# Expert blocks of a mixture-of-experts layer: one fixed block per expert, and shared half blocks for the rest

**Profile.** The page is one execution under the profiler, slowest core; times in us unless marked ns, Lnnn a source line. Parts: engine busy times, 40 slices in busy tenths (PEclk is TensorE's granted clock), DMA queues, the critical chain, the costliest instruction groups (busy, mean ns, idle before and its releaser), DMA issues.

```text
span 1282.0 us, 18826 instructions
## 1 busy us (share of the span) xinstructions
PE 1108.9 (86%) x7740; PEld 615.4 (48%) x7740; DVE 627.5 (49%) x1054; ACT 389.9 (30%) x748; POOL 123.5 (10%) x95
## 2 busy tenths in 40 slices
PE   7999999999998888878999999973699999999500
PEld 4444444444446677657764445553344444444200
DVE  2130592550006978687987877226032332232297
ACT  0000210300004655655565556220121221211043
POOL 0111001000001010100100101010100000000174
PEclk9999989999999999899999999985799999999855
DMA  7281101001100000000026000003779999999362
GB/s 235 85 333 33 33 18 48 1 0 33 49 1 2 3 3 3 2 2 3 3 97 234 33 17 17 34 18 113 268 277 342 346 366 353 330 352 331 129 237 110
DMA packets 79715, 156.88 MB, mean 122 GB/s; under 512 B 8171, under 2 KB 33036, under 8 KB 79628
## 3 DMA queue, kind: packets, MB, share of 16 engines
q1 hardware_dynamic: 73868, 134.67, 29.8%
q0 software_dynamic: 5760, 20.97, 4.6%
HBM read 126.01 MB, written 29.62 MB: 121 GB/s over the span
## 4 chain that ended last, share of the span: by engine, by line
PE 68%; DVE 23%; ACT 3%; DMA 2%; issue 2%; POOL 0%; SPq 0%; POOLq 0%; DVEq 0%; ACTq 0%
PE pb L1350 23%; PE pb L1614 13%; PE pb L1560 8%; PE pb L1426 5%; PE pb L1345 4%; DVE mixT L1284 3%; PE pb L1320 3%; DVE arena L1078 3%; PE pz L1320 2%; PE pz L1499 2%; DVE arena L1309 2%; DVE arena L1074 1%; PE pz L1483 1%; PE pb L1528 1%; DVE arena L1080 1%
## 5 line engine op out<-in xcount | busy, mean ns | idle before, releaser
L1350 PE MATMUL pb<-arena 128*128 128x512 f32 x672 | 292.7, 597 | 1.8 <-DVE arena L923 1.8
L1350 PEld LDWEIGHTS pb<-arena 128*128 128x128 f32 x672 | 128.1, 191 | 163.3 <-issue 162.1
L1426 PE MATMUL pb<-arena 64*64 64x64 f32 x2944 | 110.0, 224 | 16.3 <-DVE arena L1035 7.0
L1560 PE MATMUL pb<-mid,mixT 128*128 128x512 f32 x256 | 118.3, 596 | 0.9 <-DMA mid<-in_w_out 0.9
L1614 PE MATMUL pb<-mid,mixT 128*128 128x512 f32 x256 | 116.0, 607 | 2.8 <-issue 2.7
L1426 PEld LDWEIGHTS pb<-arena 64*64 64x64 f32 x2944 | 97.9, 138 | 36.0 <-DVE arena L1035 10.5
L1282 DVE TENSOR_SCALAR mixT<-mixT 128x256 f32<-128x256 f32 x24 | 7.1, 294 | 212.1 <-ACT mixT L864 212.1
L1614 PEld LDWEIGHTS pb<-mid,mixT 128*128 128x128 f32 x256 | 48.6, 195 | 59.6 <-issue 59.5
L698 ACT ACTIVATE mid<-pb 128x512 f32<-128x512 f32 x26 | 15.5, 597 | 185.8 <-PE pb L1350 185.8
L1320 PE MATMUL pb<-cst,arena 128*128 128x128 f32 x352 | 60.5, 288 | 9.6 <-POOL arena L648 6.7
L1560 PEld LDWEIGHTS pb<-mid,mixT 128*128 128x128 f32 x256 | 45.3, 190 | 44.5 <-issue 43.7
(11 more groups left out here) (235 smaller groups left out, 1505.7 us busy)
## 6 DMA issues: line engine op xcount, KB each, us to landing
mid<-in_moe_w_in SPq DMA_DIRECT2D x16, 2048.0 KB, 11.3
mid<-in_moe_w_down SPq DMA_DIRECT2D x16, 1024.0 KB, 13.3
vt<-in_moe_w_in SPq DMA_DIRECT2D x8, 2048.0 KB, 11.4
y_d<-mixT SPq DMA_DIRECT2D x24, 512.0 KB, 4.2
arena<-in_w_in SPq DMA_DIRECT2D x21, 512.0 KB, 4.1
qk<-in_moe_w_down SPq DMA_DIRECT2D x8, 1024.0 KB, 13.4
y_d<-vt SPq DMA_DIRECT2D x1, 7680.0 KB, 23.6
arena<-in_x SPq DMA_DIRECT2D x8, 512.0 KB, 6.5
```

The source lines that it names most:

```text
L1350: last = MM(o, wring[:, t % 4, k, :], xT[:, k, half * 512:(half + 1) * 512], start=k == 0, stop=k == KD - 1)
L1426: mm = MM(o[hs, q, :], lhs, rhs, start=first, stop=final)
L1560: last = MM(bank[6 + c], mixT[:, k, i * P:(i + 1) * P], wout[k][:, c * 512:(c + 1) * 512], start=n == 0, stop=n == 7)
```

**Old kernel.**

- median of 3 runs: 1285.04 us (1282.41 to 1287.17)
- profiled execution, its own time: 1283.83 us
- its span: 1282.0 us
- TensorE (PE) busy: 1108.9 us, 86%
- VectorE (DVE) / ScalarE (ACT) busy: 627.5 us, 49% / 389.9 us, 30%
- bytes moved, mean rate: 156.88 MB, 122 GB/s
- chain that ended last, by engine: PE 68%, DVE 23%, ACT 3%, DMA 2%
- expert blocks that ran (stores of `y_d` from a block): 24
- loads of expert weights: 24 of 2048 KB, 24 of 1024 KB

**Reference program.**

```python
def grouped_moe(x, router_w, router_b, w_in, w_down):
    affinity = jax.nn.sigmoid((xf @ router_w).astype(jnp.float32))
    select = affinity + router_b.astype(jnp.float32)
    grouped = select.reshape(-1, N_EXPERT_GROUPS, EXPERTS_PER_GROUP)
    group_score = lax.top_k(grouped, TOP_K)[0].sum(-1)
    best_group = jnp.argmax(group_score, axis=-1)
    ...
    _, idx = lax.top_k(jnp.where(in_group, select, -jnp.inf), TOP_K)
    gate = jnp.take_along_axis(affinity, idx, axis=1)
    gate = gate / gate.sum(-1, keepdims=True)
    combine = (jax.nn.one_hot(idx, N_EXPERTS, dtype=jnp.float32) * gate[..., None]).sum(1)
    for e in range(N_EXPERTS):
        gu = xf @ w_in[e]                                        # w_in[e]: 1024 x 512
        h = jax.nn.silu(gu[:, :D_EXPERT]) * gu[:, D_EXPERT:]
        out = out + combine[:, e:e + 1] * (h @ w_down[e])        # w_down[e]: 256 x 1024
```

**Modification.**

- Each expert has one fixed block of 128 rows, block e for expert e. Rows over 128 go to half blocks of 64 rows; two of them, which may be of different experts, share one block of 128. `used` now counts half blocks.
- A shared block needs the weights of both halves (two loads) and multiplies each half of its rows by its own weights, into its own half of the output's partitions.
- Five places for weights in place of three. Loads 0 and 1 are issued from the sixth tile of the output projection on, load 2 when the projection is done, load 3 and half of load 4 when the router's products are done.
- Weights are read with `(p k)` in place of `(k p)`: a partition's 8 rows of the up weights (2 of the down weights) are neighbours in DRAM. The turns take strided columns to match.
- Two tables of the sort (`place_hot`, `blk_hot`) move to `mixT`.

```diff
-BLOCKS = NE + (2 * T - NE) // P
+NH = 28
+BLOCKS = NE + NH // 2
+WS = 5
...
-        weu = [mid[:, i * 6144:i * 6144 + 4096].rearrange("p (k n) -> p k n", k=KD) for i in (1, 0)] + [vt[:, :, :]]
-        wed = [mid[:, i * 6144 + 4096:(i + 1) * 6144].rearrange("p (k n) -> p k n", k=2) for i in (1, 0)] + [qk[:, 4:6, :]]
+        place_hot = mixT[:, 4:6, :].rearrange("p a (i c) -> p a i c", c=P)
+        blk_hot = mixT[:, 6, 0:2 * NT * NBP].rearrange("p (s i b) -> p s i b", s=2, i=NT)
+        spans = [region(10240, 6144), mid[:, 6144:12288], mid[:, 0:6144]]
+        whole = [vt[:, :, :]] + [w[:, 0:4096].rearrange("p (k n) -> p k n", k=KD) for w in spans]
+        weu = [[(0, KD, w)] for w in whole]
+        weu += [[(lo, lo + 4, qk[:, j:j + 2, :].rearrange("p a (c n) -> p (a c) n", n=512)) for lo, j in ((0, 6), (4, 0))]]
+        wed = [qk[:, 4:6, :]] + [w[:, 4096:].rearrange("p (k n) -> p k n", k=2) for w in spans] + [region(8192, 2, T)]
...
         def when_used(eng, used, b):
-            return eng.If(used > b) if b >= NE else nullcontext()
+            return eng.If(used > 2 * (b - NE))
+        def loads_of(b):
+            return [b] if b < NE else [2 * b - NE, 2 * b - NE + 1]
+        def block_of(load):
+            return load if load < NE else (load + NE) // 2
...
+            def load_up(load, e):
+                if load >= WS:
+                    sp.wait_ge(S["up_done"], block_of(load - WS) + 1)
+                for lo, hi, part in weu[load % WS]:
+                    rows = moe_w_in[0, bass.ds(e, 1), :, :].rearrange("o (p k) n -> p (o k) n", p=P)[:, lo:hi, :]
+                    sp.dma_start(part, rows).then_inc(we_in[load % WS], 16)
...
             for i in range(NT):
                 sp.wait_ge(S["x1_ready"], i + 1)
                 sp.dma_start(x1_d[i * P:(i + 1) * P, :], x1[:, i, :]).then_inc(S["x1_st"], 16)
+                if i == NT - 3:
+                    sp.wait_ge(S["da_z"], NI)
+                    sp.wait_ge(S["at_evac"], NI // 2)
+                    for e in range(2):
+                        load_up(e, e)
+                        load_down(e, e)
+                if i == NT - 2:
+                    sp.wait_ge(S["op_done"], 2 * NT)
+                    load_up(2, 2)
+                    load_down(2, 2)
+            sp.wait_ge(S["rl_done"], NT)
+            load_up(3, 3)
+            load_down(3, 3)
+            load_up(4, 4)
             sp.wait_ge(S["ids_ready"], 1)
-            used = used_blocks(sp)
             for i in range(2):
                 sp.wait_ge(xg_in[i], 16)
-            for b in range(1, BLOCKS):
+            load_down(4, 4)
+            for load in range(WS, NE):
+                load_up(load, load)
+                load_down(load, load)
+                store_y(load - WS)
+            used = used_blocks(sp)
+            for b in range(NE, BLOCKS):
+                for done in {NE: [NE - 5, NE - 4], NE + 1: [NE - 3, NE - 2]}.get(b, [b - 3]):
+                    with when_used(sp, used, done) if done >= NE else nullcontext():
+                        store_y(done)
                 with when_used(sp, used, b):
-                    e = sp.value_load(ids[0:1, b:b + 1], min_val=0, max_val=NE - 1)
-                    load_up(b, e)
-                    load_down(b, e)
-                if b >= 2:
-                    with when_used(sp, used, b - 2):
-                        store_y(b - 2)
+                    for load in loads_of(b):
+                        e = sp.value_load(ids[0:1, load - NE:load - NE + 1], min_val=0, max_val=NE - 1)
+                        load_up(load, e)
+                        load_down(load, e)
...
-                    last = turn(bank[k // 4][:, (k % 4) * P:(k % 4 + 1) * P], xg[b % 2][:, k * P:(k + 1) * P])
+                    last = turn(bank[k // 4][:, (k % 4) * P:(k % 4 + 1) * P], xg[b % 2][:, k:D:KD])
...
             def up(b):
...
-                pe.wait_ge(we_in[b % 3], 16 * (b // 3 + 1))
+                loads = loads_of(b)
+                for load in loads:
+                    pe.wait_ge(we_in[load % WS], 16 * len(weu[load % WS]) * (load // WS + 1))
...
+                w = P // len(loads)
                 for k in range(KD):
-                    last = MM(bank[4 + b % 2], xgT[b % 2][:, k, :], weu[b % 3][:, k, :], start=k == 0, stop=k == KD - 1)
+                    for h, load in enumerate(loads):
+                        rows = slice(h * w, (h + 1) * w)
+                        last = MM(bank[4 + b % 2][rows, :], xgT[b % 2][:, k, rows], up_rows(load, k), start=k == 0, stop=k == KD - 1)
...
             def down(b):
...
+                w = P // len(loads)
                 for c in range(2):
                     for k in range(2):
-                        last = MM(bank[2 + c], hTb[b % 2][:, k, :], wed[b % 3][:, k, c * 512:(c + 1) * 512], start=k == 0, stop=k == 1)
+                        for h, load in enumerate(loads):
+                            rows = slice(h * w, (h + 1) * w)
+                            last = MM(bank[2 + c][rows, :], hTb[b % 2][:, k, rows], wed[load % WS][:, k, c * 512:(c + 1) * 512], start=k == 0, stop=k == 1)
```

More of the change, by code:

```diff
@@ L94, in constants @@
     hot[BUCKETS, d < 0] = NEG
-    s = np.zeros((P, 64), np.float32)
+    s = np.zeros((P, 72), np.float32)
     s[:, 0:NBP] = np.arange(NBP)
@@ L98, in constants @@
     s[32:, 32] = -1.0
+    s[:, 40:56] = np.arange(NE) * P + 1
+    s[:, 56:56 + NH // 2] = P + CH * np.arange(NH // 2)
     s[:, 33], s[:, 34], s[:, 35] = 64e-5, 1e-5, 1.0
@@ L122, in layer_kernel @@
         cst = sb("cst", [P, NCST, P])
-        small = sb("small", [P, 64])
+        small = sb("small", [P, 72])
         tok = sb("tok", [P, NT], I32)
@@ L182, in layer_kernel @@
         t5_in = sem("t5_in")
-        wd_in = [sem(f"wd_in{i}") for i in range(3)]
-        we_in = [sem(f"we_in{i}") for i in range(3)]
+        wd_in = [sem(f"wd_in{i}") for i in range(WS)]
+        we_in = [sem(f"we_in{i}") for i in range(WS)]
         xg_in = [sem(f"xg_in{i}") for i in range(2)]
@@ L473, in layer_kernel, with up_rows @@
         rl = region(9440, NT, NE)
-        place_hot = region(10240, 2 * NT, P).rearrange("p (s i) c -> p s i c", s=2)
-        blk_hot = region(12288, 2 * NT, NBP).rearrange("p (s i) b -> p s i b", s=2)
-        weu = [mid[:, i * 6144:i * 6144 + 4096].rearrange("p (k n) -> p k n", k=KD) for i in (1, 0)] + [vt[:, :, :]]
-        wed = [mid[:, i * 6144 + 4096:(i + 1) * 6144].rearrange("p (k n) -> p k n", k=2) for i in (1, 0)] + [qk[:, 4:6, :]]
+        place_hot = mixT[:, 4:6, :].rearrange("p a (i c) -> p a i c", c=P)
[5 more added lines that the diff above has]
+        wed = [qk[:, 4:6, :]] + [w[:, 4096:].rearrange("p (k n) -> p k n", k=2) for w in spans] + [region(8192, 2, T)]
+        def up_rows(load, k):
+            lo, _, part = weu[load % WS][k // 4 if load % WS == WS - 1 else 0]
+            return part[:, k - lo, :]
         xg = [mixT[:, i, :] for i in range(2)]
@@ L491, in used_blocks @@
         def used_blocks(eng):
-            return eng.value_load(ids[0:1, NBP - 1:NBP], min_val=NE, max_val=BLOCKS)
+            return eng.value_load(ids[0:1, NBP - 1:NBP], min_val=0, max_val=NH)
         def when_used(eng, used, b):
-            return eng.If(used > b) if b >= NE else nullcontext()
+            return eng.If(used > 2 * (b - NE))
[3 more added lines that the diff above has]
+            return load if load < NE else (load + NE) // 2
         def sum_bufs(i):
@@ L578, in _, with load_down, store_y @@
                     sp.dma_start(gb[:, 2 * l + n, :], g[0, l, :].partition_broadcast(P)).then_inc(S["gb_in"], 16)
+            def load_up(load, e):
[4 more added lines that the diff above has]
+                    sp.dma_start(part, rows).then_inc(we_in[load % WS], 16)
+            def load_down(load, e):
+                if load >= WS:
+                    sp.wait_ge(S["down_done"], block_of(load - WS) + 1)
+                sp.dma_start(wed[load % WS], moe_w_down[0, bass.ds(e, 1), :, :].rearrange("o (p k) n -> p (o k) n", p=P)).then_inc(wd_in[load % WS], 16)
+            def store_y(b):
+                sp.wait_ge(S["y_ev"], 2 * (b + 1))
+                sp.dma_start(y_d[b * P:(b + 1) * P, :], yb[b % 2]).then_inc(y_st[b % 2], 16)
             for i in range(NT):
@@ L581, in _ @@
                 sp.dma_start(x1_d[i * P:(i + 1) * P, :], x1[:, i, :]).then_inc(S["x1_st"], 16)
[L583 to L591, removed]
@@ L593, in store_y @@
-            def store_y(b):
-                sp.wait_ge(S["y_ev"], 2 * (b + 1))
-                sp.dma_start(y_d[b * P:(b + 1) * P, :], yb[b % 2]).then_inc(y_st[b % 2], 16)
-            sp.wait_ge(S["op_done"], 2 * NT)
-            load_up(0, 0)
-            load_down(0, 0)
+                if i == NT - 3:
[4 more added lines that the diff above has]
+                        load_down(e, e)
@@ L612, in _ @@
-            for b in (BLOCKS - 2, BLOCKS - 1):
+            load_down(4, 4)
[8 more added lines that the diff above has]
```

(102 more changed lines are left out.)

**Effect.** New time over old: 0.977, so faster.

The changed kernel takes 1254.9 us (median of 4 runs, 1251.43 to 1258.11), the kernel before 1284.55 us (median of 4 runs): a ratio of 0.977, 95% interval 0.9742 to 0.9798. That is 30 us less, where 42 were forecast. The profiled execution has a span of 1256.1 us.

The account below looks back on a forecast made before the run. TensorE was taken to set the expert stage's pace, with DMA as full. The terms were 1285 - 43 - 2 + 5 = 1245 us, and longer runs giving back a little made it 1243, range 1232 to 1262 us.

Parts of the forecast that it names:

- 20 blocks run: Expert stage: eight extra blocks most likely become eight half blocks in pairs, 20 blocks in place of 24, loads staying at 24.
- priced at 12.5 us: Shared blocks on TensorE: two 64-column halves overlap, as in attention's value products, so a pair takes 12.5 us.
- 43 and 2 us: Expert stage: 43 us less TensorE time with 20 blocks for 24; one or two microseconds less in first waits for weights.
- one clean period of 11.68 us: Expert stage on TensorE: each full block takes 11.68 us, so 24 blocks before the change take 280 us.
- some 5 us: End of the expert stage: the last pair of half blocks may wait some 5 us for its weights.
- 18 us for two loads: Shared blocks on DMA: a pair uses two loads of weights per period, which take 18 us.
- One or two microseconds: Before the first expert block: one or two microseconds go with the first waits for weights.
- a little: Weight reads in the expert stage: longer runs may give back a little, taking the sum from 1245 to 1243 us.
- 350 GB/s: DMA in the expert stage: 19 loads and 20 blocks of rows, about 80 MB, take 229 us at 350 GB/s.

**Why the prediction was right in direction and 12 us too low.**

The forecast was 1243 us, in a range of 1232 to 1262; 1254.9 was measured, against 1284.55 before. The direction and its main cause were right. The time came as near as it did partly by luck, since two terms were missed in opposite directions.

- **How many blocks run.** From 24 blocks before, it was concluded that about half of the experts lie above 128 rows, so that 20 blocks run and the loads stay at 24. The trace after shows exactly 20 blocks and 24 loads. That each of the eight extra blocks would fit into one half block of 64 rows was only likely; no row of the trace before showed it.
- **The half blocks overlap.** A shared block was priced at 12.5 us against 11.68 for a full one, from attention's products of 64 columns of weights that ran at 134 ns where 215 was the full price. It takes 11.8 to 12.1 us where the loads of its weights are cut small. In the changed kernel its up products run in 7.0 us; issued one half after the other they take 12.2 us. The Trainium skill's page "TensorE: Matmul & The Clock Gate", Part 3, The mechanism, says that products in different tiles of the array run at the same time; this trace agrees, with starts 0.01 us apart.
- **What the blocks are worth.** This is the main cause of the gain: with the rows over 128 put back into full blocks, and all else of the change kept, the kernel took 1279.4 us against 1286.6 before. So of 30 us the half blocks bring about 24.5 (1279.4 - 1254.9). TensorE set the pace at 11.7 us a block, and four blocks are gone; four periods are 47 us, and waits for weights take back about half.
- **The gain without waits was forecast too small.** The forecast's terms for it were 43 and 2 us. With the loads of the shared blocks cut to a fraction, and all work of TensorE kept, the kernel took 1231.6 us, 54.8 less than the kernel before in the same rounds (1286.4). The forecast had taken one clean period of 11.68 us for all 24 blocks; their mean was 12.03, which is about 8 us over the stage, and the shared blocks were cheaper than 12.5 us each.
- **What the weights cost: the step that failed.** The prediction compared the bytes of the whole stage with TensorE's time and allowed "some 5 us" of waiting for the last pair of half blocks. The transfers for the shared blocks cost about 23.3 us: it is 1254.9 us with them, and 1231.6 with these loads cut to a fraction. TensorE's three waits for them are 16.5 us of it. The sum over the stage hid that the need is uneven. A fixed block uses one load in 11.8 us, a shared one two. By the forecast's own 18 us for two loads, four shared blocks of 11.9 us fall 24 us behind (an estimate), less what lies ready in the five places. From 1060 to 1080 us, just ahead of the shared blocks, DMA fell to 0.47 and 0.27 busy because no load was issued, so its spare time there was lost, and then 8 loads of 3.15 MB were wanted in four periods.
- **The order of issue, which was not looked at.** About 10.5 of the 23.3 us came from the program of SyncE: two stores stand ahead of two loads and wait for results that don't exist yet, so the first load for a shared block was issued 29 us after its place was free. With each load ahead of the store DMA was 0.97 busy from 1060 to 1080 us, and the kernel took 1244.4 us. One wait of 6.8 us was left there, for the last load: near the 5 us that the forecast had allowed, in an order of issue that the changed kernel doesn't have. The diff shows this order, and the prediction read it without following what the queue would be waiting for. In the traces the stretch of the shared blocks is 69.1 us in the changed kernel, 55.9 with each load ahead of the store and 47.0 with the small loads, so the order is worth 13 us there. What is left, about 13 us by the medians and 9 by the traces, was not taken apart by a run: it may be the rate of DMA, the number of places, or the loads of up weights that still stand behind loads of down weights in the queue.
- **Slow clock behind each wait.** After a wait of 6.7 us the granted clock was 0.66 from 1120 to 1130 us, and the up products took 8.72 us in place of 7.0; behind the other two waits they took 8.7 and 9.40, so 5.8 us went this way. Here a wait for weights cost more than its own length, and the forecast had no term for it.
- **The early loads.** One or two microseconds were forecast for them. With only the first load early, the kernel took 1254.4 us, so they bring nothing here that shows. DMA caught up at 422 to 427 GB/s before the shared blocks came, and the lead can't grow beyond the five places however early it begins. The 6 us that remain when the half blocks are taken away answer to small hitches in the blocks of the kernel before, eight pauses of up to 1.0 us ahead of its up products: its mean period was 276.8 / 23 = 12.03 us, against 271.7 / 23 = 11.81. With the early loads undone, and again with the long runs undone, and all else kept, the fixed blocks had no such hitch, which leaves the five places as their likely cure; three places by themselves weren't run.
- **The long runs.** The forecast gave them "a little". Put back to 2 KB and 4 KB pieces, the kernel took 1252.7 us. The Trainium skill's page "DMA: Bandwidth & Descriptors", section Why small descriptors are slow (HBM only), gives each packet a fixed overhead of about 3 cycles beside one cycle for every 32 bytes. An estimate from these figures of the page, if each piece is one packet, is 3 of 67 cycles, 4.5%, for pieces of 2 KB and half of that for 4 KB. The traces agree in size: with short pieces there are 7508 packets for 18.29 MB from 1108 to 1155 us, 2.4 KB each, and DMA moves 389 GB/s under load against 406 with long runs; the total shows no gain from it.

**What to carry to other kernels.**

Where work is taken off the engine that sets the pace and the bytes stay, look at the stretch in which the bytes per unit of work go up, not at the sum over the stage: transfers can only be moved ahead as far as there are places for them. In a queue that works in order, put what frees the scarce engine (the next load) ahead of what waits for a later result (a store). And a saving or a cost on an engine that is waiting at that place can show up as nothing: with 5 us more of TensorE's up products in each shared block the kernel took 1256.1 us, about 1 us more and within the scatter of the runs.

**What the runs showed of the hardware that was not expected.**

- A busy share near one doesn't mean that DMA is at its rate. In the kernel before it was 0.99 busy at 358 GB/s, held back by TensorE's pace, and with the same pieces of 2 KB and 4 KB it moved 397 GB/s at 1.04 from 920 to 930 us, behind a backlog of loads. With long runs and a backlog it moved 422 to 427 GB/s at 1.01 to 1.02. The 350 GB/s used in the forecast as its rate was too low. The Trainium skill's page "DMA: Bandwidth & Descriptors", section Where 436 GB/s comes from, says that for transfers between HBM and SBUF the HBM side binds, at about 358 GB/s, and puts the fabric's ceiling at 435. With one core at work this trace moved 427, above the first and near the second, and the measurement decides.
- Products on two halves of the array overlap by their order in the queue: started within 0.01 us of each other when they alternate, and only over a few products at the border when one half's sixteen records come first (7.0 against 12.2 us for the up products of a shared block).
